# A two-layer streaming encoder on eight cores: the order of the first loads, the last wait, and some waits between them

## What was changed

In both bodies the first loads are reordered: the first half of the memory tokens, the first and second half of the first weight tile, then the second half of the memory. The prompt body rounds, splits and multiplies them in halves and warms TensorE up with 4 matmuls instead of 6; the sample body drops its 3. The memory is loaded again for layer 1 as one load instead of two. The wait for the last stores stands behind the point where both bodies join again, and the other waits for stores stand ahead of the last store. The 12 bias pieces are issued by ScalarE after each head instead of by SyncE. In the heads of the sample body TensorE starts the suffix sums on the rounded part, without waiting for the rest. Normalisations of layer 1 move in the order, `h1` is waited for tile by tile, and the rounding of tiles behind the output projection is spread otherwise. The diff, cut to its core:

```diff
@@ -150,20 +150,20 @@
             self.freed = {("u", 0): ("out", KT - 1), ("in", 2): ("mk", 1, MH - 1), ("in", 0): ("mv", 1, MT - 1, 0),
                           ("in", 1): ("mv", 1, MT - 1, 1)}
             self.bias_at = ("in", 1)
-            self.mem_again = (T_OUT0 + 12, T_OUT0 + 14)
-            self.when = {"s": [2, 3, 5, 6], "t": [4, 5, 7, 8], "v": [5, 6, 8, 9]}
+            self.mem_again = T_OUT0 + 14
+            self.when = {"s": [2, 3, 5, 7], "t": [4, 5, 7, 8], "v": [5, 6, 8, 9]}
             self.groups = [(0, P, 0), (P, CHUNK, 0)]
             self.own_groups = [(0, CHUNK, 0)]
             self.kcols = KEYS
             self.v1 = [(0, P, 0, 0), (P, CHUNK, 0, 1)]
         self.tok_before = (0, 2 * KT)
-        self.hi_behind = ((9,), (10,), (11,), (), (12, 13), (14, 15), (16, 17), (18, 19))
-        self.lo_behind = ((8,), (9,), (10,), (11,), (12, 13), (14, 15), (16, 17), (18,))
-        self.rest_behind = {4: (0, 1), 5: (2, 3), 6: (4, 5, 6, 7)}
-        self.warm = 3 if past else 6
+        self.hi_behind = ((9,), (10,), (11,), (12, 13), (14, 15), (16,), (17, 18), (19,))
+        self.lo_behind = ((8,), (9,), (10,), (11, 12), (13, 14), (15, 16), (17,), (18,))
+        self.rest_behind = {5: (0, 1, 2, 3), 6: (4, 5, 6, 7)}
...
@@ -205,12 +205,13 @@
     turns = {i + 1: (x + "t", g) for i, (x, g) in enumerate(OWN) if x != "out1"}
-    order, scored = [], []
+    order, scored, last = [], [], len(attention_units(sh)) - 1
     for i, x in enumerate(OWN[:-2]):
         order.append(x)
         if i in turns:
             order.append(turns[i])
-        order += [("n", u) for u in scored]
+        if not sh.past:
+            order += [("n", u) for u in scored if u != last]
         order += [(step, u) for step in ("v", "t") for u, at in enumerate(sh.when[step]) if at == i]
         gates = [("gate%d" % n, turns[i][1]) if i in turns and turns[i][0] == "z1t" else None for n in (1, 2, 3)]
         order.append(gates[0])
@@ -219,6 +220,8 @@
             order.append(("s", u))
             if u == scored[0]:
                 order.append(gates[1])
+            if sh.past or u == last:
+                order.append(("n", u))
         if not scored:
             order.append(gates[1])
...
@@ -284,6 +287,7 @@
         def _(eng):
             bodies[0]["first_loads"](eng)
             both(eng, "sync")
+            eng.wait_ge(sems["y_stored"], 32)
         @block.gpsimd
         def _(eng):
...
@@ -475,6 +479,12 @@
     def bank(name):
         return plan[name][0]
+
+    def mem_landed(eng, l, k):
+
+        eng.wait_ge(S("mem_in"), 16 * (l + 1))
+        if k >= KT // 2 and not l:
+            eng.wait_ge(S("mem_rest_in"), 16)
     def projected(eng, name):
...
@@ -549,10 +559,13 @@
             sp.dma_start(w_in[:, w, :, :], a["weights"][w].rearrange("p (k n) -> p k n", k=KT)).then_inc(S(f"w_in{w}"), 16)
         sp.dma_start(gains[:, :, :, :], a["gains"].rearrange("p (c l k) -> p c l k", c=3, l=2)).then_inc(S("gains_in"), 16)
-        for half in range(2):
-            ks = slice(half * KT // 2, (half + 1) * KT // 2)
-            sp.dma_start(mt[:, ks, :], a["mem"][:, ks, :]).then_inc(S(f"mem_in{half}"), 16)
-        for w in range(4):
+        first, rest = slice(0, KT // 2), slice(KT // 2, KT)
+        tile = a["weights"][0].rearrange("p (k n) -> p k n", k=KT)
+        sp.dma_start(mt[:, first, :], a["mem"][:, first, :]).then_inc(S("mem_in"), 16)
+        sp.dma_start(w_in[:, 0, first, :], tile[:, first, :]).then_inc(S("w_first"), 16)
+        sp.dma_start(w_in[:, 0, rest, :], tile[:, rest, :]).then_inc(S("w_in0"), 16)
+        sp.dma_start(mt[:, rest, :], a["mem"][:, rest, :]).then_inc(S("mem_rest_in"), 16)
+        for w in range(1, 4):
             load_tile(w)
         sp.dma_start(consts[:, :], a["consts"]).then_inc(S("consts_in"), 16)
...
@@ -620,12 +629,11 @@
                 sp.wait_ge(S("half_used"), use[1] + 1)
             else:
                 projected(sp, use)
-            for half in range(2):
-                if w == sh.mem_again[half]:
-                    if not sh.past:
-
-                        sp.wait_ge(S("o_ready"), SBH)
-                    load_mem_half(half)
+            if w == sh.mem_again:
+                if not sh.past:
+
+                    sp.wait_ge(S("o_ready"), SBH)
+                sp.dma_start(mt[:, :, :], a["mem"]).then_inc(S("mem_in"), 16)
             if w == T_OUT0 + 2 * EARLY_OUT:
                 if sh.past:
...
@@ -644,12 +652,6 @@
             if w == T_V + sh.ring + 1:
                 sp.wait_ge(S("bias_sb"), 1)
                 sp.dma_start(a["bias_rows"], bias_rows[0:SWH, :]).then_inc(S("bias_out"), 16)
-            t, rest = divmod(w - (T_HEAD + 8), 2)
-            if rest == 0 and 0 <= t < SWT:
-
-                sp.wait_ge(S("bias_out"), 16)
-                src = bass.AP(a["bias_rows"].tensor, 2 * t * REL + CHUNK - 1, [[REL, 2], [-1, CHUNK], [1, KEYS]])
-                sp.dma_start(a["bias_full"][:, t, :].rearrange("(h q) k -> h q k", h=2), src).then_inc(S("bias_full"), 16)
             if w == T_QM + RING and not sh.past:
                 store_mem(0)
             if w == T_HEAD + sh.ring + 2:
...
@@ -689,14 +691,13 @@
                 sp.dma_start(a["out_wv"][:, 0:1, :], v1[:, 0, 0:1, 0:SWN * SWD]).then_inc(S("w_stored"), 16)
                 sp.dma_start(a["out_wv"][0:CHUNK, 1:2, :], v1[0:CHUNK, 0, 1:2, 0:SWN * SWD]).then_inc(S("w_stored"), 16)
-        store_out(sp, 1)
-        sp.wait_ge(S("y_stored"), 32)
         sp.wait_ge(S("k_stored0"), 16 * SBH // 2)
         sp.wait_ge(S("k_stored1"), 16 * SBH // 2)
         sp.wait_ge(S("v_stored"), 16)
         if not sh.past:
             sp.wait_ge(S("m_stored"), 64)
         sp.wait_ge(S("w_stored"), 48)
+        store_out(sp, 1)
...
@@ -786,6 +787,7 @@
                 out = claim(name)
                 if sh.past:
+                    pe.wait_ge(S("w_first"), 16)
                     s = weights(T_MEM[l] + m)
                     for k in range(KT):
                         if m == 0:
@@ -795,7 +797,22 @@
                     yield
                     continue
                 s = (T_MEM[l] + m) % RING
-                pe.wait_ge(S("w_hi_done"), T_MEM[l] + m + 1)
+                if m == 0 and not l:
+
+                    for half in range(2):
+                        ks = range(half * KT // 2, (half + 1) * KT // 2)
+                        pe.wait_ge(S("w_first_hi"), half + 1)
+                        for k in ks:
+                            pe.wait_ge(S("tok_lo"), k + 1)
+                            mm(out[:, 0:MEM], w_hi[:, s, k, :], mh_hi[:, k, :], k == 0)
+                            mm(out[:, 0:MEM], w_hi[:, s, k, :], mh_lo[:, k, :], False)
+                        pe.wait_ge(S("w_first_lo"), half + 1)
+                        for k in ks:
+                            i = mm(out[:, 0:MEM], w_lo[:, s, k, :], mh_hi[:, k, :], False)
+                    finish(i, name)
+                    yield
+                    continue
+                pe.wait_ge(S("w_hi_done"), T_MEM[l] + m)
                 if m == 0 and l:
...
@@ -969,18 +984,29 @@
         def suffixes(hd):
-            pe.wait_ge(S("sp_lo_done"), hd + 1)
+            def carried(part):
+                for out, src, n in sh.carries:
+                    i = mm(flat[:, out:out + n], minus[:, :], part[:, src:src + n], False)
+                return i
+
+            if sh.past:
+                pe.wait_ge(S("sp_hi_done"), hd + 1)
+            else:
+                pe.wait_ge(S("sp_lo_done"), hd + 1)
             for part in (sp_hi, sp_lo):
+                if sh.past and part is sp_lo:
+                    pe.wait_ge(S("carry_hi_done"), hd + 1)
+                    carried(carry_hi)
+                    pe.wait_ge(S("sp_lo_done"), hd + 1)
                 for c0 in range(0, SB, 512):
                     c1 = min(SB, c0 + 512)
                     mm(flat[:, c0:c1], suffix[:, :], part[:, c0:c1], False)
                 for out, src, n in sh.later:
                     mm(flat[:, out:out + n], minus[:, :], part[:, src:src + n], False)
             pe.wait_ge(S("carry_lo_done"), hd + 1)
-            for part in (carry_hi, carry_lo):
-                for out, src, n in sh.carries:
-                    i = mm(flat[:, out:out + n], minus[:, :], part[:, src:src + n], False)
-            i.then_inc(S("arg_ready"), 1)
+            if not sh.past:
+                carried(carry_hi)
+            carried(carry_lo).then_inc(S("arg_ready"), 1)
         def outputs(hd):
             pe.wait_ge(S("a_done"), hd + 1)
...
@@ -1049,10 +1075,11 @@
             pe.wait_ge(S(f"w1_in{s}"), 16 * (turn + 1))
             return w1[s]
-        pe.wait_ge(S("h1_ready"), 1)
         for n, (t0, cnt, j, blk) in enumerate(sh.v1):
             out, wt = claim(("v1", n)), raw(T_V1)
             for k in range(KT):
+                if n == 0:
+                    pe.wait_ge(S("h1_ready"), k + 1)
```

(69 more changed lines are left out.)

## The computation

```python
def rmsnorm(x, g):
    y = x * rsqrt(mean(x * x, -1) + 1e-6)
    return y * g

for i in range(2):                       # D_MODEL 1024, 512 prompt and 64 sampled tokens
    hp, hs = rmsnorm(xp, pre_norm[i]), rmsnorm(xs, pre_norm[i])
    mk, mv = split(rmsnorm(mem_prompt, mem_norm[i]) @ w_mem_kv[i])     # 256 memory tokens, 4 heads of 128
    if i == 0:                           # stick-breaking attention, 12 heads of 128
        q, k, v, qm, z = split(h @ w_in_a)
        z_ = q @ k.T * 128 ** -0.5
        log_1m = where(causal, log_sigmoid(-z_), 0)
        suffix = cumsum(log_1m, reverse=True) - log_1m
        o = where(causal, exp(log_sigmoid(z_) + suffix), 0) @ v
    else:                                # window attention, 24 query heads of 64, 3 key heads, window 128
        q, k, v, qm, z = split(h @ w_in_b)
        o = softmax_with_sink(q @ k.T * 64 ** -0.5 + relative_bias, sink) @ v
    om = softmax(qm @ mk.T * 128 ** -0.5) @ mv
    x = x + rmsnorm((concat(o, om) * silu(z)) @ w_out[i], post_norm[i])
```

## Where the time went without the edit

| what | before |
|---|---|
| time, median of 3 (range) | 464.46 us (464.42 to 467.7) |
| profiled execution: its own time | 466.97 us |
| its span on the slowest core (core 0) | 465.4 us |
| spans of cores 0 to 6 | 465.4, 458.6, 462.9, 460.1, 462.7, 458.7, 459.9 us |
| span of core 7 | 462.6 us |
| busy on core 0 | PE 441.8 us (95%), DVE 282.2, ACT 186.3, POOL 133.5 |
| core 0, 10 to 20 us: PE busy, granted clock | 7.45 us, 0.83 |
| core 5, 10 to 20 us: PE busy, granted clock | 9.96 us, 1.00 |
| core 0, 440 to 465 us: PE busy, granted clock | 15.15 us, 0.84 |

### Profiler output for the unedited kernel

How to read it: one execution, slowest core, us unless ns; L and a number is a source line. 1 busy time by engine, 2 the same in 40 slices (tenths; PEclk the granted TensorE clock), 3 DMA queues, 4 the chain that set the end, 5 groups by cost and what they waited for, 6 DMA issues and landing times.

```text
span 465.4 us, 8748 instructions; the slowest of 8 cores (458.6 to 465.4 us)
## 1 busy us (share of the span) xinstructions
PE 441.8 (95%) x3086; PEld 394.9 (85%) x3086; DVE 282.2 (61%) x513; ACT 186.3 (40%) x306; POOL 133.5 (29%) x60
## 2 busy tenths in 40 slices
PE   5899999999999999999999999999999989998991
PEld 2899999997999899989999999999889987665661
DVE  3779311344984778777678667788568720565312
ACT  4694412244152544354454543454655200142500
POOL 0000444496250734466444566430000000000000
PEclk9899999999999999999999999999999999998996
DMA  7978322496012743666434344354996999999601
GB/s 211 306 238 249 142 91 92 136 239 214 19 74 92 230 111 105 208 207 198 130 109 121 105 139 138 103 171 152 284 323 216 302 345 337 365 336 306 243 0 29
DMA packets 28556, 86.27 MB, mean 185 GB/s; under 512 B 5348, under 2 KB 8476, under 8 KB 28380
## 3 DMA queue, kind: packets, MB, share of 16 engines
q1 hardware_dynamic: 26252, 85.13, 57.7%
q10 hardware_dynamic: 2256, 0.53, 0.5%
HBM read 82.18 MB, written 4.64 MB: 187 GB/s over the span
## 4 chain that ended last, share of the span: by engine, by line
PE 82%; DVE 6%; DMA 4%; issue 3%; ACT 3%; SPq 0%; DVEq 0%; ACTq 0%
PE ps L728 80%; DMA w_in<-weights 4%; PE ps L731 2%; ACT prompt_w_hi L1210 1%; DVE prompt_w_lo L1496 1%; DVE prompt_mh_lo L1468 1%; DVE prompt_carry_hi L1672 1%; DVE prompt_yT L1456 1%; DVE prompt_h L1456 1%; ACT prompt_prob L1415 0%; DVE prompt_prob L1832 0%; DVE prompt_stat L1836 0%; ACT prompt_y_sq L1213 0%; DVE prompt_rstd L1441 0%; DVE prompt_sb_e L1654 0%
## 5 line engine op out<-in xcount | busy, mean ns | idle before, releaser
L709 POOL TENSOR_TENSOR prompt_w_lo<-w_in,prompt_w_hi 128x1024 fp32r<-128x1024 f32 x56 | 133.3, 2405 | 179.7 <-ACT prompt_w_hi L1210 101.5
L728 PE MATMUL ps<-prompt_h,prompt_w_hi 128*128 128x384 f32 (+1 forms) x448 | 135.5, 376 | 0.0
L1210 ACT ACTIVATE prompt_w_hi<-w_in 128x1024 fp32r<-128x1024 f32 x88 | 90.8, 1051 | 64.4 <-DMA w_in<-weights 64.3
L728 PE MATMUL ps<-prompt_h,prompt_w_lo 128*128 128x192 f32 (+1 forms) x352 | 102.2, 290 | 0.0
L728 PEld LDWEIGHTS ps<-prompt_h,prompt_w_hi 128*128 128x128 f32 x448 | 83.3, 188 | 7.8
L728 PEld LDWEIGHTS ps<-prompt_h,prompt_w_lo 128*128 128x128 f32 x352 | 66.8, 190 | 4.6
L728 PE MATMUL ps<-prompt_w_hi,prompt_h 128*128 128x256 f32 x384 | 68.9, 281 | 0.0
L728 PEld LDWEIGHTS ps<-prompt_w_hi,prompt_h 128*128 128x128 f32 x384 | 59.2, 188 | 0.4 <-issue 0.4
L728 PE MATMUL ps<-prompt_w_lo,prompt_h 128*128 128x256 f32 x192 | 54.1, 282 | 0.0
L1496 DVE TENSOR_TENSOR prompt_w_lo<-w_in,prompt_w_hi 128x1024 fp32r<-128x1024 f32 x32 | 39.0, 1244 | 7.9 <-ACT prompt_w_hi L1210 7.7
L728 PE MATMUL ps<-prompt_u,prompt_w_hi 128*128 128x384 f32 x128 | 37.2, 362 | 1.8 <-DVE prompt_w_lo L1496 1.8
(11 more groups left out here) (192 smaller groups left out, 695.6 us busy)
## 6 DMA issues: line engine op xcount, KB each, us to landing
w_in<-weights SPq DMA_DIRECT2D x88, 512.0 KB, 4.9
prompt_w<-weights SPq DMA_DIRECT2D x26, 1024.0 KB, 19.0
mem_tok<-mem SPq DMA_DIRECT2D x4, 512.0 KB, 7.1
prompt_x_tok<-x SPq DMA_DIRECT2D x4, 512.0 KB, 8.6
bias_full<-bias_rows SPq DMA_DIRECT2D x12, 96.0 KB
prompt_bias<-bias_full SPq DMA_DIRECT2D x1, 1152.0 KB, 22.8
out_mk<-prompt_mem_kT SPq DMA_DIRECT2D x2, 512.0 KB, 12.8
out_mv<-prompt_mem_v SPq DMA_DIRECT2D x2, 512.0 KB, 14.0
```

What stands on the lines that cost most here:

```text
L709: G.tensor_tensor(w_lo[:, s, :, :], w_in[:, s, :, :], w_hi[:, s, :, :].bitcast(F32), ALU.subtract).then_inc(S("w_lo_done"), 1)
L728: return nc.tensor.matmul(out, lhs, rhs, start=start, stop=True, skip_group_check=True)
L1210: A(w_hi[:, w % RING, :, :], w_in[:, w % RING, :, :], ACT.Copy).then_inc(S("w_hi_done"), 1)
```

## On the chip

Faster: a run takes 0.7% less time than it did.

The changed kernel takes 462.11 us (median of 10 runs) against 465.12 us before (10 runs); the ratio is 0.993, with a 95% interval of 0.9911 to 0.9948. So it is faster, by 3.0 us, where 458.3 us and a gain of 6.2 us had been forecast; the range ended at 462. The profiled execution took 462.77 us, with a span of 461.2 us on its slowest core, now core 4.

A forecast was written before the change was run, and what follows sets the result against it. TensorE was taken to bound cores 0 to 6, busy 441.8 of 465.4 us on core 0. Start 1.2, middle 2.8 and end 2.2 us sum to 6.2 us, giving 458.3 us, range 454.5 to 462.

The forecast's parts named there:

- the start: First matmul on the memory, waiting 2.55 us for the first tile's rounding: loading and rounding in halves saves 1.2 us.
- the new order: Behind the output projection: reordered rounding removes a third of TensorE's 2.7 us of waits for split tiles.
- the full DMA: At the start: weight loads keep the DMA full until 30 us, which may take back some of the saving.
- The waits of layer 1: Waits of 1.3 us for layer 1's first input tiles and 1.3 us for a query evacuation: nearly all removed.
- The end: After the last store's issue: the jump out of the branch runs while the store is under way, saving 2.2 us.
- Core 7: Must follow from 462.6 us: earlier suffix sums take off most of its 7.9 us wait, ending below the others.
- the forecast's way to a slower kernel: ScalarE's bias issues delay each head's exponentials by 0.6 us; with colder TensorE, core 7 takes about 466 us; chance 0.03.

## Looking back

### Why the prediction was wrong

**The outcome and its main cause.** A gain of 6.2 us was forecast, to 458.3 us, and 3.0 us were measured, 462.11 against 465.12 us. The main cause is a loss that the forecast did not have: in the changed order behind the output projection, the rests of the memory's rounding reach TensorE late in the memory projection of layer 1. With the loads and the order of that stretch put back, and all else as changed, the kernel took 459.34 us, and the four key tiles 12.8 us instead of 16.1 us. That is 465.12 - 459.34 = 5.8 us less than before (ratio 0.9855, 0.9821 to 0.9888). That this comes close to the forecast 6.2 us is luck in part: hardly any of the 1.2 us forecast for the start is in it, and nothing of the 0.9 us for the new order. In the profiled executions the mean span of cores 0 to 6 fell by 4.9 us, from 461.2 to 456.3 us.

**The step that failed: "the new order should remove a third of the waits for split tiles".** The forecast gave the reordered rounding a gain of 0.9 us, as that share of the 2.7 us for which TensorE of core 0 waited for split tiles. The gain is real: the output projection got 0.9 us shorter, and TensorE's waits in it fell from 1.2 to 0.4 us on the mean of cores 0 to 6. But the same order made the key tiles behind it 3.4 us longer. The forecast looked only at waits that were there, and asked nothing of work that was just in time. In the kernel before, core 1's VectorE began the last four rests at 345.31 us and TensorE read the first rests at 345.88 us, without a wait. After, the last four came at 349.68 us, TensorE waited 2.29 us, and its granted clock averaged 0.66 from 350 to 355 us. On the mean of cores 0 to 6 this wait was 2.0 us, and six of the seven cores also ran 3.4 or 6.8 us at half clock.

**Load or order.** With only the memory's load put back into two halves the kernel took 461.88 us and the key tiles 15.4 us, so the late load alone explains little. With only the order put back it took 465.12 us: ScalarE then waited 5.45 us for the memory on core 1, and the output projection took 48.9 us. The order was needed for the late load, and both together are worse than both as they were, by 462.11 - 459.34 = 2.8 us. Taking four of the memory's rests at once on VectorE is not the reason: with the loads and the order put back but for this, the kernel took 459.19 us. Whether it is the lists, which let ScalarE and VectorE take some weight tiles one block earlier, or ScalarE's rounding of the memory ahead of them stays open. The traces point to the lists: with only the load put back, ScalarE waited 3.2 us for weight tiles around block 4, on the mean of cores 0 to 6, and not at all for the memory.

**The start, forecast at 1.2 us.** Next to nothing of it could be found. The first matmul ran 2.7 us earlier on the mean, yet the first block of values began at 38.2 us against 37.8 us. Over all kernels profiled it began at 37.1 to 38.2 us with the new start and at 37.8 and 38.0 us with the old one, so some tenths may be left. The forecast named the full DMA as what might take some of it back; on core 1 it took all. There the last quarter of the tokens landed at 32.14 us (before: 30.97 us), and the eighth weight tile at 28.99 us (before: 27.81 us), although SyncE had issued that tile 0.8 us earlier. TensorE waited for the tile instead, on core 1 at 32.57 us in the changed kernel:

```profile
32.57 0.36 PE L729 MATMUL ps<-prompt_w_hi,prompt_mh_hi 128*128 128x256 f32 x1 [1.91 <-DVE prompt_w_lo L1536]
```

Behind this wait core 1 also ran 3.4 us at half clock. With the old start put back into the changed kernel, it took 462.53 us.

**The waits of layer 1, left at 1.9 us.** The forecast wanted nearly all of two waits of 1.3 us and a third of 2.7 us, and put that at 2.8 us. Nearly all of 2.6 us and 0.9 us is nearly 3.5 us, so its own sum was up to 0.7 us short; 2.8 - 0.9 leaves 1.9 us for the two waits. The tile-by-tile wait for `h1` brought 1.7 us between the memory's values and the first use of `h1`, where the wait before was 1.3 us. The query's wait of 1.3 us went too, but waits of 0.5 and 0.4 us came in its place; that stretch is 0.8 us shorter, of which 0.2 us come from core 0, which had lost clock there before. Right in mechanism, and in sum 1.7 + 0.6 = 2.3 us, more than the 1.9 us and less than the 2.6 us.

**The end, forecast at 2.2 us** for letting the jump out of the branch run while the last store is under way. It brought 2.4 us, and with the wait for the last stores back in the branch alone the kernel took 464.61 us. Before, SyncE of core 1 left the branch at 455.72 us and its next instruction began at 458.40 us. The 2.7 us of that jump came after the store had landed; now they run while the store is on its way. They are not hidden whole: on six of the seven cores 3.2 to 3.5 us pass after the change from the branch to SyncE's next instruction, and that comes 0.2 to 0.6 us after the landing; on core 4 alone the store ends last. Core 7, whose body comes second and has no jump to make, needed only 0.5 us from the landing to the end before the change. The Trainium skill, page "Runtime: NRT & Kernel Launch", section "Instruction fetch mechanics", says that a taken branch to a page not at hand must first have its target fetched; the difference between core 7 and the others agrees with that.

**Core 7.** It was to end below the others, since earlier suffix sums would take off most of a wait of 7.9 us, and it did. That wait is gone, but waits of 2.2 and 1.9 us stand in its place, which leaves 3.8 us. Its span fell by 17.6 us, far more. Two waits for the load of the past keys, 3.9 us together, are gone as well, which the forecast did not have, and with them 17 us at half clock, which had cost about 8.5 us (an estimate, half of them). No run tells which part of the change took those two waits away. The profiled execution flatters the change, too: in eleven further ones of the kernel before its span was 450.7 to 464.3 us, and after the change it was 444.1 to 449.0 us in nine. The bias pieces on ScalarE did no harm there; ScalarE still waits 53.7 us for TensorE ahead of the heads' first operation (60.9 us before). Each bias piece took ScalarE about 0.6 us to issue, as forecast, but the forecast's way to a slower kernel did not come about.

### What to carry to other kernels

Before a reordering is priced by the waits that it removes, look in the timeline for consumers that start just behind their producer without a wait: they have no slack, and whatever moves the producer's work back turns up there, here on six of seven cores with the clock's fall on top. An earlier start was worth next to nothing here, since the transfers that the next stage needs landed no earlier; compare landings, not first matmuls. And a wait for a last store belongs behind everything that can run while the store is under way, a jump out of a branch included.

### What was not expected of the hardware

The jump out of the first body costs 2.7 us on SyncE of core 1 (2.4 to 3.0 us on cores 0 to 6), and hid in a tail that looks like the store's. In the kernel before, the time from the landing of the last store to the end was 3.1 to 3.6 us on cores 0 to 6 and 0.5 us on core 7; after, it is 0.3 to 0.9 us on cores 0 to 6.

A wait does not settle what the clock does behind it. In the changed kernel a wait of 1.0 us on core 6 had 3.4 us at half clock behind it, and one of 1.3 us on core 0 had none; with only the memory's load put back, waits of 2.0 us went both ways.

Core 7 gained more than its removed waits, as its clock came back. Before, it ran at half clock for 6.8 us from 136.3 us and for 10.2 us from 191.0 us. Both stretches stand beside a wait for the past keys, 1.0 us that ended at 135.6 us and 2.9 us that ended at 192.8 us, and not beside the shorter waits for `sp_lo` (0.9 us at most) that nine of the twelve heads had:

```profile
PE ps L728 <- DMA sample_past_kT<-past_k: 3.9, 2, 2.9
```

From 140 to 280 us, before and then after:

```profile
140.00:280.00 140.00, 129.41 (x1026) 0.95 0.65 222
```

```profile
140.00:280.00 140.00, 136.35 (x1086) 1.00 0.70 258
```

It runs 60 matmuls more in the same 140 us, at full clock throughout.
